# Moving modulation rows and columns between the phases of a two-block transformer kernel

**Profile.** The page is one execution under the profiler, slowest core; times in us unless marked ns, Lnnn a source line. Parts: engine busy times, 40 slices in busy tenths (PEclk is TensorE's granted clock), DMA queues, the critical chain, the costliest instruction groups (busy, mean ns, idle before and its releaser), DMA issues.

```text
span 3798.0 us, 61746 instructions
## 1 busy us (share of the span) xinstructions
PE 3541.9 (93%) x26910; PEld 2969.5 (78%) x26910; DVE 2121.8 (56%) x3407; ACT 1416.1 (37%) x2309; POOL 136.1 (4%) x242
## 2 busy tenths in 40 slices
PE   6999998888899999999987999999999989999898
PEld 4887885787778878877775998777887768879898
DVE  3765455777756753555376554653464443566675
ACT  3223334443432223322244543443242232445553
POOL 0110000000000100011000000020000000010000
PEclk8999998899999999999998999999999999999999
DMA  6664120000025642566326552221224552234453
GB/s 222 217 192 133 56 87 28 3 3 3 3 78 184 204 155 89 164 204 145 107 89 225 165 187 90 66 68 67 89 89 166 179 176 98 81 93 129 151 183 111
DMA packets 267262, 453.90 MB, mean 120 GB/s; under 512 B 15249, under 2 KB 158737, under 8 KB 260721
## 3 DMA queue, kind: packets, MB, share of 16 engines
q1 hardware_dynamic: 242448, 366.18, 29.4%
q0 software_dynamic: 24544, 83.78, 7.4%
HBM read 447.24 MB, written 1.94 MB: 118 GB/s over the span
## 4 chain that ended last, share of the span: by engine, by line
PE 78%; DVE 13%; ACT 4%; DMA 4%; issue 1%; SPq 0%; DVEq 0%; ACTq 0%
PE bank L1128 77%; DVE W L1956 3%; DVE W L1947 3%; DVE WR L1947 2%; ACT W L1602 2%; ACT WR L1602 1%; PE bank L1373 1%; DMA ring<-in_w_up 1%; DMA ring<-in_w_mod 1%; DMA ring<-in_w_ada 1%; DVE H L1947 1%; DVE HL L1947 1%; DMA ring<-in_ffn_out 1%; DVE X L1956 0%; ACT H L1602 0%
## 5 line engine op out<-in xcount | busy, mean ns | idle before, releaser
L1128 PE MATMUL bank<-HH,WR 128*128 128x512 f32 (+1 forms) x9312 | 2437.6, 348 | 80.2 <-DVE WR L1947 49.5
L1128 PEld LDWEIGHTS bank<-HH,WR 128*128 128x128 f32 x9312 | 1647.1, 193 | 331.6 <-DVE WR L1947 60.5
L1128 PE MATMUL bank<-HL,WR 128*128 128x512 f32 (+1 forms) x4656 | 1605.4, 345 | 0.0
L1947 DVE TENSOR_TENSOR WR<-ring,WR 128x2048 fp32r<-128x2048 f32 (+3 forms) x300 | 673.3, 2249 | 545.2 <-ACT WR L1602 544.5
L1128 PEld LDWEIGHTS bank<-HL,WR 128*128 128x128 f32 x4656 | 898.0, 193 | 97.4
L1602 ACT ACTIVATE WR<-ring 128x2048 fp32r<-128x2048 f32 (+3 forms) x300 | 561.7, 1880 | 816.2 <-PE bank L1128 641.5
L1602 ACT ACTIVATE W<-bank 64x256 f32<-64x256 f32 (+4 forms) x675 | 293.5, 444 | 796.9 <-PE bank L1128 750.7
L1128 PE MATMUL bank<-W 64*64 64x64 f32 (+5 forms) x6304 | 350.8, 249 | 48.1 <-ACT W L1602 27.1
L1128 PEld LDWEIGHTS bank<-W 64*64 64x64 f32 (+3 forms) x6304 | 266.2, 141 | 120.2 <-ACT W L1602 44.8
L1956 DVE SCALAR_TENSOR_TENSOR W<-ring,vec,W 128x1024 f32<-128x1024 f32 x224 | 277.1, 1280 | 56.0 <-DMA ring<-in_w_mod 48.8
L1956 DVE SCALAR_TENSOR_TENSOR W<-bank,vec,W 128x510 f32<-128x510 f32 (+1 forms) x206 | 130.5, 634 | 190.5 <-ACT W L1602 186.8
(11 more groups left out here) (114 smaller groups left out, 2205.8 us busy)
## 6 DMA issues: line engine op xcount, KB each, us to landing
ring<-in_ffn_in SPq DMA_DIRECT2D x176, 512.0 KB, 5.1
ring<-in_w_mod POOLq DMA_DIRECT2D x128, 512.0 KB, 4.6
ring<-in_w_in SPq DMA_DIRECT2D x52, 1024.0 KB, 5.1
ring<-in_ffn_out SPq DMA_DIRECT2D x176, 256.0 KB, 3.7
ring<-in_w_up SPq DMA_DIRECT2D x88, 512.0 KB, 5.1
ring<-in_w_ada SPq DMA_DIRECT2D x40, 1024.0 KB, 6.3
ring<-in_w_down SPq DMA_DIRECT2D x88, 256.0 KB, 3.5
ring<-in_w_mod SPq DMA_DIRECT2D x8, 1024.0 KB, 8.4
```

Of the source, the lines that this page charges most:

```text
L1128: return e.matmul(o, l, r, start=start, stop=stop, skip_group_check=True)
L1947: put(e.tensor_tensor(o, a, b, op), *events)
```

**Timings so far.**

| | before |
|---|---|
| median of 3 runs | 3801.24 us (3799.85 to 3815.19) |
| the profiled execution | 3799.85 us, span 3798.0 us |
| TensorE matmul busy | 3541.9 us (93%) |
| VectorE busy | 2121.8 us (56%) |
| ScalarE busy | 1416.1 us (37%) |
| DMA, mean | 120 GB/s |
| chain that ended last | PE 78%, DVE 13%, ACT 4%, DMA 4% |

**Computes.**

```python
# first block, layers 0 and 1: FFN, mixer, FFN, each with its shift, scale and gate (9 x 1024 columns)
#   layer 0's mixer: global attention and a two-way WKV scan; layer 1's: window attention
# second block, for l in 0, 1:
mod = (silu_c @ w_ada[l] + b_ada[l])[:, None, :]
mod_c = silu_cc @ w_ada[l] + b_ada[l]
sh1, sc1, gt1, sh2, sc2, gt2 = jnp.split(mod, N_MOD_2, axis=-1)
a_x = modulate_2(rms_norm_2(h_x, g_mix[l]), sh1, sc1)
...
def swiglu(h, w_in, w_out):
    gate, up = jnp.split(h @ w_in, 2, axis=-1)
    return (jax.nn.silu(gate) * up) @ w_out

def wkv7_scan(S0, inputs, reverse):
    ...
    def step(S, inp):
        r, w, k, v, kk, a = inp
        S = (S * w[:, :, None, :]
             - jnp.einsum('bhvk,bhk->bhv', S, kk)[..., None] * (kk * a)[:, :, None, :]
             + v[..., None] * k[:, :, None, :])
        return S, jnp.einsum('bhvk,bhk->bhv', S, r)
```

**Patch.** Rows are split between the two matmuls of a feed-forward: 40 row slabs go with the first at rate 0.55 a step (before, 48 at 0.6) and 8 with the second at rate 0.9; the rows' ring slot is held until the second ends. Columns 6144 to 9215 of layer 1's `w_mod` (`m1`, blocks 3 and 4: twelve 1 MB slabs), formerly rows for one conditioning vector, are computed as columns inside the scan, after rounds 2, 6, 25, 26 and 27 of its chunks. Block 1 of `a0` (2048 columns), formerly columns in the odd mixer, becomes rows of the third feed-forward. The `skew` step moves from behind the third feed-forward into the second, behind its fifth slab.

```diff
--- before.py
+++ after.py
@@ -550,7 +550,7 @@
             "m0": (A["w_mod"][0], 9216, "b_mod0", "cc", PLAN9, 0), "m1": (A["w_mod"][1], 9216, "b_mod1", "cc", PLAN9, 1),
             "a0": (A["w_ada"][0], 6144, "b_ada0", "cc2", {1: "g_mix0", 4: "g_ffn0"}, 0),
             "a1": (A["w_ada"][1], 6144, "b_ada1", "cc2", {1: "g_mix1", 4: "g_ffn1"}, 1)}
-        PREVIOUS = {"a0": ("m0", 0)}
+        PREVIOUS = {"a0": ("m1", 4)}
         PENDING = []
 
         def columns(t, blocks):
@@ -562,7 +562,7 @@
             for b in blocks:
                 nc_ = min(2048, n - 2048 * b)
                 ks = 2048 // nc_
-                MROW[t, b] = wv(24576 + 512 * (b % 2), [512])
+                MROW[t, b] = hold.get("mrow", [wv(24576 + 512 * i, [512]) for i in range(2)])[b % 2]
                 for k in range(0, KD, ks):
                     s = slab([(w[P * k:P * (k + ks), 2048 * b:2048 * b + nc_], 0, 0)], ks, nc_, "raw")
                     ORDER.append(("mod_mm", t, b, k, ks, nc_ // 512, s))
@@ -589,8 +589,8 @@
             ORDER.extend(steps_)
             del steps_[:]
 
-        def background(gen, rate, late=0):
-            tick = [-rate * late]
+        def background(gen, rate):
+            tick = [0.0]
 
             def step():
                 tick[0] += rate
@@ -599,7 +599,7 @@
                     next(gen, None)
             return step
 
-        def ffn(name, w_in, w_out, i0, ntok, mod, after, bg=None, rows=None, deep=None):
+        def ffn(name, w_in, w_out, i0, ntok, mod, after, bg=None, rows=None):
             modnorm("n" + name, ntok, mod, i0, i0 + 1)
             groups = [[g * 256, g * 256 + P, FF + g * 256, FF + g * 256 + P] for g in range(11)]
             if rows:
@@ -612,11 +612,10 @@
                 for _ in rows[0]:
                     pass
                 now(PENDING)
-            if rows and not deep:
-                rows_end()
-            lin_deep(name + "o", w_out, G, ntok, mod, i0 + 2, after, name + "i", each=background(*deep) if deep else None)
-            if deep:
-                for _ in deep[0]:
+            lin_deep(name + "o", w_out, G, ntok, mod, i0 + 2, after, name + "i",
+                     each=background(rows[2], rows[3]) if rows else None)
+            if rows:
+                for _ in rows[2]:
                     pass
                 rows_end()
 
@@ -665,7 +664,7 @@
                     v_ready=(DVES, ("vt", "ev", 3))))
             return units
 
-        def even_mixer():
+        def even_mixer(mods0, mods1):
             wi = A["even_w_in"][0]
             ORDER.append(("inputs_rest",))
             modnorm("ne", NT, 0, 3, 4)
@@ -713,8 +712,9 @@
                     lora.append(("k_dir", (n - 2) // 4, (n - 2) % 4))
             lora.append(("lora_g",))
             hold["keep"] = SLABS[s]["ring"]
-            woven(lora, att)
-            rwkv(s)
+            woven(lora, att, taken(lambda: list(mods0)))
+            hold["mrow"] = [slot(s)[:, i, :] for i in range(2)]
+            rwkv(s, mods1)
             release()
             out = taken(lambda: lin("eout", "add", A["even_w_out"][0], chunks(0, 8), KD, NT, ready="eo", mod=0, idx=5, norm="n2"))
             a, b, c = readout()
@@ -768,20 +768,30 @@
         WKV_OFF = [[256 + 64 * c for c in range(4)] + [64 * c for c in range(4)],
                    [256 + 64 * c for c in (3, 2, 1, 0)] + [64 * c for c in (3, 2, 1, 0)]]
         ROUNDS = 29
+        WKV_MODS = (2, 6, 25, 26, 27)
         PZ = [[small[:, 8 * d + 4 * a:8 * d + 4 * a + 4] for a in range(2)] for d in range(2)]
 
-        def rwkv(s):
+        def rwkv(s, mods1):
             tiles = [H[:, k, :] for k in range(4)] + [F[:, 12, :], F[:, 13, :], slot(s)[:, 3, :], wv(11776, [512])]
             tiles += [wv(512 * i, [512]) for i in range(8)] + [wv(24576 + 512 * i, [512]) for i in range(7)]
             for n in ("al be ka rho pi alt bet kat vt n nt aak n2 n2t jd arb ark w1t w2 S U to").split():
                 T[n] = Tile(tiles.pop(0))
             barrier()
             ORDER.append(("wkv_start",))
+            mods = taken(lambda: list(mods1))
+            share = len(mods) / 41
             ORDER.extend(("wkv", d) for d in range(2))
+            done = 0
             for c in range(8):
                 for r in range(1, ROUNDS + 1):
                     ORDER.extend(("wkv", d) for d in range(2))
+                    if r in WKV_MODS:
+                        upto = round(share * (5 * c + WKV_MODS.index(r) + 1 + c // 7))
+                        ORDER.extend(mods[done:upto])
+                        done = upto
+            ORDER.extend(mods[done:])
             hold["slot"], hold["keep"] = hold["keep"], None
+            del hold["mrow"]
             barrier()
 
         def readout():
@@ -1008,7 +1018,11 @@
                 ORDER.append(("gain", name, k, dst, gain))
             barrier()
 
-        cols = {"m0": columns("m0", [0]), "a0": columns("a0", [1, 2]), "a1": columns("a1", [0, 1, 2])}
+        def skewed():
+            ORDER.append(("skew",))
+            yield
+
+        cols = {"m0": columns("m0", [0]), "m1": columns("m1", [3, 4]), "a0": columns("a0", [2]), "a1": columns("a1", [0, 1, 2])}
         ORDER.append(("begin",))
         next(cols["m0"])
         ORDER.append(("warm",))
@@ -1034,13 +1048,12 @@
         ORDER.append(("split_next",))
         pairs_of = lambda t, a, b, nv=2: [(t, idx, nv) for idx in range(a, b)]
         ffn("f00", A["ffn_in"][0, 0], A["ffn_out"][0, 0], 0, NT, 0, "ne",
-            rows=(row_sums(pairs_of("m0", 2, 8), 1), 0.6))
-        even_mixer()
-        ffn("2", A["ffn_in"][0, 1], A["ffn_out"][0, 1], 6, NT, 0, "nf10",
-            rows=(row_sums(pairs_of("m0", 8, 9) + pairs_of("m1", 0, 5), 1), 0.6))
+            rows=(row_sums(pairs_of("m0", 2, 7), 0), 0.55, row_sums(pairs_of("m0", 7, 8), 0), 0.9))
+        even_mixer(cols["m0"], cols["m1"])
+        ffn("2", A["ffn_in"][0, 1], A["ffn_out"][0, 1], 6, NT, 0, "nf10", (skewed(), 0.2),
+            rows=(row_sums(pairs_of("m0", 8, 9) + pairs_of("m1", 0, 4), 0), 0.55, row_sums(pairs_of("m1", 4, 5), 0), 0.9))
         ffn("f10", A["ffn_in"][1, 0], A["ffn_out"][1, 0], 0, NT, 1, "no",
-            rows=(row_sums(pairs_of("m1", 5, 9, 1) + pairs_of("a0", 0, 2), 1), 0.6))
-        ORDER.append(("skew",))
+            rows=(row_sums(pairs_of("m1", 5, 6, 1) + pairs_of("a0", 0, 3), 1), 0.55, row_sums(pairs_of("a0", 3, 4), 0), 0.9))
         odd_mixer(cols["a0"])
         ffn("11", A["ffn_in"][1, 1], A["ffn_out"][1, 1], 6, 256, 1, "fin", (context2(), 1.0))
         for l in range(2):
```

**Forecast.** TensorE was taken to bound the feed-forward phases, stopped mainly at the seams. Terms -33 + 3 - 11 + 11 + 6 = -24 us gave 3777 us, 8 in 10 between 3754 and 3799; slower by over 0.5% had chance 0.09.

**After the run.** Run time went up by 0.73%.

| | before | after |
|---|---|---|
| median, 7 runs each | 3800.86 us | 3830.28 us |
| ratio, 95% interval | | 1.0073 (1.0056 to 1.009) |
| profiled execution, span | 3798.0 us | 3822.7 us |
| TensorE matmul busy | 3541.9 us | 3546.5 us |
| VectorE busy | 2121.8 us | 2132.5 us |

A forecast was written before the change was run, and what follows sets the result against it.

The forecast's parts named there:

- seams of the three feed-forwards, without the rows moved behind them: Between each feed-forward's matmuls: VectorE finishes row sums before the seam, copies leave the third; 33 us back of 29 idle plus clock.
- eight row slabs moved behind each seam: After each feed-forward's seam: the eight moved slabs come in a burst, charged 3 us.
- bias-table copies inside the second feed-forward: Second feed-forward: row slabs queue behind copies, weight splits follow; two slabs split ahead, so TensorE loses only about 6 us.
- columns in the scan: Chunked scan: twelve slabs, 13 us plus two transposes, partly hidden in 48.5 us idle; one bank held; charged 11 us.
- half the columns out of the odd mixer: Odd mixer: half of sixteen 1 MB slabs go, TensorE idle 17.9 of 75 us; 11 us expected back.
- The other half of the step: At the seams: with 40 row slabs at rate 0.55 instead of 48 at 0.6, VectorE should be done before the seam.
- the clock at 9 us at most: At the three seams: granted clock 0.87 to 0.90 instead of about 1.00, worth at most another 9 us.
- The way to the other side: Scan's eight chunks each 4 us longer (32 us), copies stall 20 us, seams return 30, mixer 11: about 3815 us.

**Why the prediction was wrong.**

The forecast was 24 us faster, 3777 us; measured was 0.73% slower, 3830.28 us against 3800.86, or +24.7 us between the two traces. Its terms and what they were, a seam being the place where the second matmul of a feed-forward follows the first:

| term | forecast, us | measured, us |
|---|---|---|
| seams of the three feed-forwards, without the rows moved behind them | -33 | -52 |
| eight row slabs moved behind each seam | +3 | +35 |
| bias-table copies inside the second feed-forward | +6 | +25 |
| columns in the scan | +11 | +22 |
| half the columns out of the odd mixer | -11 | -8.5 |

The costs are read from runs in which that one thing was taken back. The -52 is a remainder: without the copies' 25.1 us the three feed-forwards are 17.0 us shorter than before, and with the moved rows spread out another 34.7. The 3.4 us that the five terms leave lie mostly in the second block (2.3), which differed by up to 9 us between executions with the same second block.

**Main cause: three added costs, charged at 20 us, were 81.5.** The largest is the burst of rows behind the seams, 34.7 us; the copies are 25.1 and the columns 21.7. Taking back one of the first two is enough to undo the slowdown. With the moved rows at rate 0.2 and nothing else changed, the kernel took 3788.17 us, ratio 0.9968 to the kernel before (0.9955 to 0.998). With the 16 small copies alone put back behind the third feed-forward it took 3801.91 us, ratio 1.001 (1.000 to 1.0021). The two together were not run; 25.1 us off the first would make about 3763 us, an estimate.

**The seams.** The step that failed most was "the eight slabs moved behind the seam come in a burst there; I charge 3 us". The burst was named rightly, and its price was not worked out. Six matmuls, one step, took about 1.4 us there, so at 0.9 row slabs a step a slab was due every 1.5 us, while its two operations alone take VectorE 2.5 us. Five slabs (ten operations and two waits for loads, 14.5 us at the first seam) came ahead of the third weight split in VectorE's order, and TensorE waited 9.1, 9.4 and 10.0 us, then ran at a granted clock of 0.86 to 0.89 over the seams' windows, a mean of the 1.2 and 2.4 GHz levels. With the rate lowered to 0.2 the feed-forwards shrank by 10.9, 12.2 and 11.6 us, and the clock over the seams was 1.00. The other half of the step held: the forecast had VectorE done with its rows before the seam, and the wait for the last row sums is gone. So one stall was traded for another; the design gave the time back, and the rate took it again.

The gain itself was charged too low, and not all of it is explained. The forecast put the clock at 9 us at most; the busy times of its three windows, each with the part of the clock that was missing (27.3 x 0.13, 27.9 x 0.10 and 52.5 x 0.11), give 12. With 29 us of idle time that makes 41 of the 52. Also, in the third feed-forward 32 row slabs stayed ahead of the seam and not 40, 40 in all after 48. Where the rest comes from stays open.

**The copies.** The step that failed was "two slabs are split ahead, so TensorE should lose only about 6 us". The chain itself was named rightly (GpSimd stands, row slabs queue behind, VectorE works in order, the split waits), and the old trace had the length of the standing: 26.6 us, and 24.1 us after the change. But GpSimd had first issued copies for 12 us, so the row slabs that VectorE needed next left 37 us after the first copy (1211.59 to 1248.47); they landed at 1257.14, and VectorE was idle for 32.11 us until then. The next split was done at 1265.7, behind row operations: TensorE had worked on for 18 us on what was split already (to 1243.2) and then waited 22.6 us. With the copies issued at the start of the scan the second feed-forward with its out-projection fell by 25.3 us too, but the scan grew by 6.9 us. Behind the third feed-forward GpSimd stands as long (25.6 us), but no row slab follows.

**The scan.** The forecast blamed a held accumulation bank and let part of the matmuls hide in 48.5 us of idle time. Neither was so. With the bank held and no columns the stretch with the scan was 3.5 us longer than with no columns at all, and the whole time no longer (3805.80 and 3808.37 us). With the column matmuls on a resident tile and no loads it was 19.1 us longer. What the matmuls cost was mis-sized as well. The eight slabs of 2048 columns took 1.07 us each, but two of the four of 1024 columns took 1.91, and the other two, at a granted clock of 0.54 and 0.57, 3.46 and 3.38; so twelve made 19.2 us instead of 13, and a transpose 1.1. The Trainium skill, "TensorE: Matmul & The Clock Gate", Part 3: Packing small matmuls — row/col tiling, says that matmuls in different tiles of the array run concurrently. The trace agrees: at a granted clock of 1.00 eight instructions in four column groups took 1.07 us and in two groups 1.91.

None of it was hidden, because TensorE's idle time there is not free. TensorE and VectorE wait for each other in turn, and what TensorE does first, VectorE waits for. VectorE's largest waits for TensorE in the scan, before and then after (total, times, longest):

```profile
DVE W L1959 <- PE bank L1128: 20.8, 42, 1.0
DVE W L1956 <- PE bank L1128: 19.8, 8, 2.6
```
```profile
DVE W L1972 <- PE bank L1141: 31.3, 50, 2.5
DVE W L1969 <- PE bank L1141: 22.9, 8, 3.8
```

All of VectorE's waits for TensorE together went from 52.2 to 72.2 us, by the 20 us that TensorE's busy time grew. TensorE's own waits for VectorE fell by 9 us, but 6.4 us of gaps appeared whose releaser the profile does not show (none before, 0.2 without the columns, 2.0 with the matmuls alone); what they wait for stays open.

**The odd mixer** gave less than forecast: the stretch is 8.5 us shorter in this trace, and 4.2 to 7.6 us shorter in the six other executions with the same mixer, against 11. The forecast pointed to TensorE's idle time, and that did not shrink: 18.6 us of 67 now, 17.9 of 75 before. TensorE's waits for loads fell from 6.4 to 3.4 us, but those for ScalarE rose from 6.6 to 10.3. What went is its busy time, from 57.1 to 48.4 us, about the eight column slabs at 1.06 us.

The way to the other side that the forecast named had the copies at 20 us, near the 25 measured, and the scan at 32, too high; it gave the seams 30 us back, where 17 were left with the burst of rows. Its figures add up to 3812 us, not to the 3815 that it gives, and either is 15 us or more short of the result.

**What to carry to other kernels.**

In an engine's in-order list a background step costs not its duration but what stands behind it: compare its rate with the pace that its loads and its engine can hold (here a rate of 0.9 against 0.2 a step was worth 35 us), and place it where the next needed step is far away. Before filling an engine's idle time, see whether another engine's waits end on it; here TensorE and VectorE waited for each other in turn, and 20.6 us of added work lengthened the scan's window by 20. A slow queue is best entered where nothing later in the same queue is needed soon: the same copies cost 25 us in one place and about 1 us in another.

**What was not expected of the hardware.**

The 16 copies, 54.2 KB each, hold the DMA engines out of proportion to their bytes. While they ran after the change (1206 to 1266 us) the DMA share and GB/s stand last in the row, and the slabs that SyncE loaded between 1205 and 1260 us took (last figure, us to landing):

```profile
1206.00:1266.00 60.00, 37.43 (x172) 29.87 (x171) 23.01 (x22) 7.42 (x6) 16.04 (x22) 0.85 0.71 100
```
```profile
ring<-in_ffn_in SPq DMA_DIRECT2D x4, 512.0 KB, 22.1
```

The engines were 71% busy at 100 GB/s; in the first feed-forward, without copies (61 to 296 us), they were 61% busy at 198 GB/s. The 512 KB took 22.1 us, against a median of 5.1 over the whole run. The Trainium skill, "DMA: Bandwidth & Descriptors", Rules for kernel authors, says of many small transfers that under 64 KB one pays mostly overhead. The trace agrees that these were dear, as 16 times 54.2 KB kept GpSimd from the next load for 37 us, but not that their size alone makes them so: the 64 copies of 64.0 KB that GpSimd later makes from the same table landed in a median of 2.3 us, these 16 in 14.1. The program writes each of the 16 as 448 runs of 124 bytes; no run here separates that from the size or from the number issued at once.
